# Sums of squares of the norms in the sweeps: the last three and the root moved behind the next tile's second product

**Profile.** How to read it: one execution, slowest core, us unless ns; L and a number is a source line. 1 busy time by engine, 2 the same in 40 slices (tenths; PEclk the granted TensorE clock), 3 DMA queues, 4 the chain that set the end, 5 groups by cost and what they waited for, 6 DMA issues and landing times.

```text
span 2695.4 us, 56018 instructions; the slowest of 8 cores (2666.4 to 2695.4 us)
## 1 busy us (share of the span) xinstructions
PE 2607.2 (97%) x20836; PEld 1968.7 (73%) x20836; DVE 1785.8 (66%) x3055; ACT 516.1 (19%) x1362; POOL 678.2 (25%) x962
## 2 busy tenths in 40 slices
PE   4999999999999999999989989999999999999996
PEld 2566666688888888888846655568888888888883
DVE  2334433777777787777782557577777778777777
ACT  2313210310110101011043455331011010101104
POOL 0012211004122140403203667400412214040320
PEclk9999999999999999999999998999999999999999
DMA  8574548054445444454545542605454544445444
GB/s 204 109 115 79 97 64 142 3 94 77 85 76 94 79 79 81 78 94 72 87 100 89 105 81 36 128 1 95 74 85 79 92 82 79 79 79 91 74 65 133
DMA packets 80189, 232.86 MB, mean 86 GB/s; under 512 B 11488, under 2 KB 24352, under 8 KB 79904
## 3 DMA queue, kind: packets, MB, share of 16 engines
q0 software_dynamic: 61648, 204.79, 44.6%
q1 hardware_dynamic: 18272, 24.41, 3.1%
HBM read 424.80 MB, written 11.11 MB: 162 GB/s over the span
## 4 chain that ended last, share of the span: by engine, by line
PE 92%; DVE 4%; issue 1%; DMA 1%; ACT 1%; SPq 0%; DVEq 0%; POOL 0%; ACTq 0%; POOLq 0%
PE bank L1135 40%; PE bank L908 28%; PE bank L1187 19%; PE bank L1040 1%; PE bank L1052 1%; DMA sbe_rx<-xe 1%; DVE sbe_rx L1408 1%; DVE sbe_rx L1411 1%; DVE sbe_rb L1411 1%; PE bank L973 0%; PE bank L928 0%; DVE sbe_rc L1408 0%; ACT sbe_rn L1215 0%; DMA sbe_rc<-cwk 0%; DVE bank L1425 0%
## 5 line engine op out<-in xcount | busy, mean ns | idle before, releaser
L1408 DVE TENSOR_TENSOR sbe_rx<-sbe_rx,bank 128x544 f32<-128x544 f32 (+2 forms) x848 | 547.4, 654 | 197.2 <-PE bank L908 119.5
L1408 DVE TENSOR_TENSOR sbe_rc<-sbe_rc,bank 128x544 f32<-128x544 f32 (+3 forms) x552 | 382.8, 696 | 431.3 <-PE bank L1135 307.2
L1215 ACT ACTIVATE sbe_rc<-bank 128x544 f32<-128x544 f32 (+7 forms) x248 | 140.0, 566 | 1597.0 <-PE bank L1135 1044.1
L908 PE MATMUL bank<-sbe_ra,sbe_rs 128*128 128x364 bf16 (+2 forms) x2512 | 401.8, 317 | 1.2 <-ACT sbe_ra L1215 0.6
L908 PEld LDWEIGHTS bank<-sbe_ra,sbe_rs 128*128 128x128 bf16 x2512 | 242.2, 98 | 140.0 <-issue 9.4
L908 PE MATMUL bank<-sbe_rb,sbe_rs 128*128 128x364 bf16 (+1 forms) x1680 | 272.7, 318 | 0.2 <-issue 0.2
L1135 PE MATMUL bank<-sbe_rb,sbe_rc 128*128 128x272 bf16 x2016 | 254.1, 279 | 0.0
L1135 PE MATMUL bank<-sbe_ra,sbe_rc 128*128 128x272 bf16 x2016 | 254.1, 279 | 0.0
L908 PEld LDWEIGHTS bank<-sbe_rb,sbe_rs 128*128 128x128 bf16 x1680 | 161.1, 98 | 94.0 <-issue 6.2
L1135 PE MATMUL bank<-sbe_ra,sbe_rs 128*128 128x272 bf16 x1792 | 225.8, 279 | 0.5 <-DVE sbe_rc L1408 0.5
L1135 PE MATMUL bank<-sbe_rb,sbe_rs 128*128 128x272 bf16 x1776 | 223.8, 279 | 0.5 <-DVE sbe_rc L1408 0.5
(11 more groups left out here) (194 smaller groups left out, 3295.1 us busy)
## 6 DMA issues: line engine op xcount, KB each, us to landing
sbe_rs<-w_gate POOLq DMA_DIRECT2D x80, 512.0 KB, 5.9
sbe_rs<-w_up POOLq DMA_DIRECT2D x77, 512.0 KB, 5.5
sbe_rs<-w_down_pairs POOLq DMA_DIRECT2D x70, 512.0 KB, 6.3
sbe_rs<-conv_w_in POOLq DMA_DIRECT2D x37, 512.0 KB, 10.5
sbe_rs<-w_out_a POOLq DMA_DIRECT2D x32, 320.0 KB, 4.3
sbe_rs<-attn_w_in POOLq DMA_DIRECT2D x20, 512.0 KB, 7.1
sbe_rx<-xe SPq DMA_DIRECT2D x8, 728.0 KB, 14.0
y<-sbe_rx SPq DMA_DIRECT2D x8, 728.0 KB, 4.3
```

The lines of the kernel that those rows point to most:

```text
L908: i = e.matmul(out, lhsT=lhs(k), rhs=rhs(k), start=k == 0, stop=k == n - 1)
L1215: return e.activation(out=out, in_=in_, func=func, **kw)
L1408: return e.tensor_tensor(out=out, in0=a, in1=b, op=op)
```

**Old kernel.**

| | us |
|---|---|
| median of 3 runs | 2698.85 (2696.04 to 2700.68) |
| the profiled execution | 2696.93 |
| its span, slowest core (core 2) | 2695.4 |
| spans of the even cores | 2692.2, 2695.4, 2694.2, 2694.9 |
| spans of the odd cores | 2668.4, 2666.4, 2669.4, 2666.4 |
| mean granted clock of TensorE, per core | 0.991 to 0.995 |

**Computes.**

```python
def rmsnorm(x, g):
    xf = x.astype(jnp.float32)
    r = lax.rsqrt(jnp.mean(xf * xf, axis=-1, keepdims=True) + EPS)
    return (xf * r).astype(x.dtype) * g

for i in range(DEPTH):                       # DEPTH = 2, D_MODEL = 2048
    mkv = rmsnorm(mem_prompt, norm_mem[i]) @ w_mem_kv[i]
    hp = rmsnorm(xp, norm_mix[i])            # the same for the samples xs
    # even layer: gated short convolution; odd layer: sliding-window attention;
    # both beside a cross-attention into the memory; one output projection
    op = mixer(hp) @ w_out
    xp = xp + op
    xp = xp + (silu(h @ w_gate) * (h @ w_up)) @ w_down      # h = rmsnorm(xp, norm_ffn[i])
y_prompt = rmsnorm(xp, norm_final)
```

**Modification.**

`square` takes how many sums to keep back at row 15; in the sweeps it is 3. `close` issues what was kept back, then the root, and puts the applications on the list. In a sweep it is called after product 1 of the next tile; after the last tile of p2 it is called after the first g product, with eight applications behind the first u and eight behind the second; after the last tile of dn in layer 0 after the first k product, with all sixteen; after the last tile of dn in layer 1 at once. The two `sg` buffers move to another place in region RC, since the squares' buffers are still in use when the first Silu writes; odd cores' stores from that place are waited for in layer 1.

```diff
-    def square(self, nid, c):
+    def square(self, nid, c, keep=0):
 ...
-        while len(m["got"]) > (m["nbufs"] // 2 if c < 15 else 0):
+        while len(m["got"]) > (m["nbufs"] // 2 if c < 15 else keep):
             self.step("one", nid, m["got"].pop(0))
+
+    def close(self, nid):
+        for c in self.norms[nid]["got"]:
+            self.step("one", nid, c)
+        self.root(nid)
+        self.pending += [(nid, c) for c in range(16)]
 ...
         for ti in range(3):
             for d in range(16):
                 p.dense(kind + (ti, d), nk, *weights)
-                if nid:
-                    p.square(nid + (ti,), d)
-                    p.run(2 if d >= 8 else 1)
-            if nid:
-                p.run(len(p.pending))
-                p.root(nid + (ti,))
-                p.pending += [(nid + (ti,), c) for c in range(16)]
+                if ti and d == 1:
+                    p.close(nid + (ti - 1,))
+                p.square(nid + (ti,), d, 3)
+                p.run(2 if d >= 8 else 1)
+            p.run(len(p.pending))
             if after and ti == 0:
                 after()
 ...
                 p.dense(("g", l, j, ti), 16, ("wg", l, j))
+                if ti == 0 and j == 0:
+                    p.close(("ffn", l, 2))
                 p.entry("sg", 2, (l, j, ti))
                 p.dense(("u", l, j, ti), 16, ("wu", l, j))
+                if ti == 0:
+                    p.run(8)
 ...
     sweep(("p2", 0), ("ffn", 0), TB, 6, ws)
-    p.run(len(p.pending))
     ffn(0, TB, "f0", ("n1",))
 
     p.use("c", [("awin", k) for k in range(4)])
-    p.run(len(p.pending))
 ...
             p.dense(("k", ti, gp), 16, ("awin", gp))
+            if (ti, gp) == (0, 0):
+                p.close(("n1", 2))
+                p.run(len(p.pending))
 ...
     sweep(("p2", 1), ("ffn", 1), T1, 6, ws, att_over)
-    p.run(len(p.pending))
     p.pools["G"] = [0, 1, 2, 3, 4, 5]
     ffn(1, T1, "f1", ("fin",))
+    p.close(("fin", 2))
     p.run(len(p.pending))
 ...
-        sg = [view("RC", 1600 * i, (400,), F32) for i in range(2)]
+        sg = [view("RC", TO + 1600 * i, (400,), F32) for i in range(2)]
 ...
                     i_, old = p.ring["sg", s[1:]]
+                    if l:
+                        stored(q, 1)
```

**Effect.** The kernel needs nearly the same time, 0.24% less.

The changed kernel takes 2691.42 us (median of 16 runs) where the kernel before takes 2697.36 (16 runs beside them). The ratio is 0.9976, 95% interval 0.9969 to 0.9984: 6.5 us less, 4.3 to 8.4. The profiled execution took 2691.51. Forecast were 2689.0 and a gain of 9.9, so the direction was right, the time lies in the range, and the gain was forecast half as large again as it is.

The account below looks back on a forecast made before the run. TensorE, 92% of the chain, bounds the kernel, VectorE dn's tiles 1 and 2. Gains 6.8 + 2.1 + 0.64 = 9.6 us, 9.9 off the slowest core's span, give 2687.0 profiled, plus 1.9 for the median: 2689.0; range 2684.5 to 2694.0.

Parts of the forecast that it names:

- What bounds the kernel; p2's ends: TensorE bounds p2; each tile end shrinks from 1.74 us to 0.61, 3.41 us per layer, 6.8 in two.
- the third end: End of p2's third tile, before the first g product: taken as 1.76 us, 0.02 above the others.
- VectorE just fits in p2, by 0.03.: Second tile of p2: sum 12 can start at 493.05, TensorE is there at 493.08; a miss is paid as 0.03.
- Six ends alike: The six tile ends of the two p2 sweeps, alike to 0.02 us, each gain 1.13.
- Term: A: Stage from pass 1 through p2 of layer 0 to behind the feed-forward's first products: gain 3.41 us.
- Term: C: Stage from p2 of layer 1 to behind its feed-forward's first products: gain 3.41 us.
- dn, layer 0: Dn sweep into the k products: gain 1.13 + 1.50 less 0.46 for late sums, 2.17, taken as 2.1 us.
- A + 4.70: Dn, tile 1 to 2: with A the start of add 12, the first application moves from A + 4.23 to A + 4.70.
- dn, layer 1: Dn sweep at the kernel's end, where nothing hides the last root: gain 1.13 - 0.49 = 0.64 us.
- ScalarE's switches: Products g and u: four more table loads, 5.1 us, cost nothing; rival with them on the path 2694.4, chance 0.02.
- VectorE takes it back: Rival: p2 tiles turn VectorE-bound and k waits for applications; gain only 5.2 us, 2693.6, chance 0.12.
- The clock: Rival: clock halves in dn tiles 1 and 2, 6.5 us more a tile, 2715 with all four; chance 0.04.

Follow-up runs that it names:

- VectorE relieved: Changed kernel, odd applications in the norms of p2 and dn writing only half the columns; pass 1 and p2 of layer 0 202.07 us, p2 of layer 1 89.98.
- p2 only: Changed kernel with the dn sweeps and k products as before; pass 1 and p2 of layer 0 202.42 us, p2 of layer 1 90.64.
- the banks' turns set: Changed kernel with the turn of PSUM banks set at both places where the set changes in p2 of layer 1; 2690.21 us for 2691.68.
- dn alone: Changed kernel with p2, g and u as before; dn of layer 0 to the first k product 47.10 us, dn of layer 1 63.33 to 63.50.

**Why the prediction was right where it was, and where it was not.**

- *What bounds the kernel; p2's ends.* Right: TensorE bounds the inner part of p2, and with VectorE relieved the stages give 3.59 in layer 0 and, by adding the bank's 0.80, 3.61 in layer 1, for 3.41. The forecast took the third end for 1.76 from the chain; start to start it held 0.17 more than the inner ones.
- *"VectorE just fits in p2, by 0.03."* This step failed, and its size with it. The fit was worked out for the second end, and it holds there. The forecast let it stand for the third end, and priced a miss of 0.03 at 0.03. Three things come on top at the third end. The last tile has 360 columns, so TensorE goes from product 2 to product 15 in 13.73 us instead of 13.88, while VectorE applies a tile of 364 and needs 12.03 instead of 12.07 from its first application to add 12: sum 12 is 0.13 us late (p2 only, layer 0). Once it is late, the first g starts 0.34 behind it instead of 0.15. And in layer 0 Exp is 0.28 late. Together some 0.6 us, less the 0.18 that the third end had more to give. Term: A 2.98 for 3.41.
- *Six ends alike.* The step that failed in layer 1. They were alike before because the 1.74 us at each covered what else was there: at the first end a bank whose add came last. Uncovered, it costs 0.80; the third end loses the rest. Term: C 2.40 for 3.41, and 3.23 with the banks' turns set.
- *dn, layer 0.* The mechanism held step by step: VectorE's pace 12.06, the first application 0.25 later in the sweep (1367.08 for 1366.95, and the sweep began 0.12 earlier) for 0.26, that of tile 2 at A + 4.75 for A + 4.70; k started 1.69 behind add 12 instead of 1.47, since it starts 0.38 behind the sum that waited (1397.23 to 1397.61) and not 0.15. Stage 2.43 for 2.63. The k products of tile 2 show no wait.
- *dn, layer 1.* 0.24 for 0.64. The pace of 12.07 is there; the miss is one step, the first application of tile 2 at A + 5.11 for A + 4.70, 0.45 us behind the root instead of 0.08. All even cores show it, and so do the kernel with shortened applications and the one with dn alone, whose p2 is the old one; the kernels with the old dn don't. In layer 0 the same end has no such gap. It is a late start like those of ScalarE above, of 0.37 us; what delays it I could not show, and it stays open.
- *ScalarE's switches.* Nine loads instead of five, as counted (1366 instructions of ScalarE for 1362); those of layer 0's products g and u are at 516.26, 518.05 and 521.66:

```profile
516.26 1.28 ACT L1224 ACT_TABLE_LOAD   x1 [1.37 <-PE bank L917]
517.56 0.47 ACT L1224 ACTIVATE sbe_rc<-bank 128x364 f32<-128x364 f32 x1
518.05 1.28 ACT L1224 ACT_TABLE_LOAD   x1
519.34 0.47 ACT L1224 ACTIVATE sbe_rn<-bank 128x360 f32<-128x360 f32 x1
```

  No matmul waits for them. The Trainium skill (ScalarE: Activation LUTs, What ACT_TABLE_LOAD costs) adds a drain of about 1.38 us to each switch; here the next instruction starts 0.01 to 0.02 us after a load, and the load 0.02 after the instruction before it, so only the 1.28 is paid.
- *Rivals.* "VectorE takes it back" gave the right engine and the wrong share: 0.6 us of A and 0.4 of C, not 4.4 in all. The clock did not fall in the sweeps, or the stages of the four even cores wouldn't agree within 0.1; from 1384 to 1386, where it stood at 0.50 on core 2 before, it is 1.00.

```profile
1384.00:1386.00 2.00, 1.70 (x12) 0.94 (x11) 2.00 (x5) 0.72 (x3) 0.00 (x0) 1.00 0.03 8
```

- *From the stages to the time.* The forecast took the slowest core down by the whole sum, 9.6, and 0.3 for the choice of core. The sum was 2.0 too large (0.43 + 0.2 + 1.01 + 0.40, from the table), and the slowest of four cores follows their mean only on average. That 2691.42 lies so near to 2689.0 is in part luck: the gain was 3.4 us smaller than forecast, but the kernel before, with 16 runs for 3, came out at 2697.36 instead of 2698.85.

**What to carry to other kernels.**

A wait that is taken away uncovers what stood under it: before counting "six ends alike", ask at each end which buffer the next product takes and who empties it last, since a wait of 0.6 us inside one of 1.7 shows in no row. When an edit removes a wait and the time stays, list the waits again before blaming the engine that the chain names: here a bank's turn, moved at one place, collided at the next. A fit of 0.03 us between two engines has to be worked out at every end, and a miss costs more than itself: here a sum 0.13 us late made the next section start 0.3 us late.

For gains of a few us on several cores, compare stages between fixed marks and the mean span of like cores; the slowest core of one run scatters by more than the effect.

**What the runs showed of the hardware.**

Halving the columns of VectorE's application (128x364 to 128x182, f32 in, bf16 out) took it from 590 to 399 ns, a third less and not half; the kernel's end is then set by stores that run 5.4 us past the last application.

Single instructions start late at places that depend on the program and are the same on all four even cores: 0.28 us on ScalarE (Exp 0.84 us behind its Ln instead of 0.56), 0.37 on VectorE (0.45 us behind the root instead of 0.08). Such a start costs nothing where its engine has room, and moved a stage by 0.25 to 0.4 us where it hadn't.
